# Two blocks of four layers: all modulation tiles of the second and third layer computed in the first layer's feed-forward

## The chip, the cores and the metric

The kernel runs on one core of one Trainium2 chip. The metric is the device time of one execution in microseconds, the median of several runs. The profile is one more execution, taken by the hardware profiler.

## The reference

Two blocks of two layers each work on 256 latent rows and 256 context rows of width 1024. Every layer takes six vectors of 1024 from its condition (shift, scale and gate, twice), normalizes, mixes the rows, adds the result, normalizes again, and ends in a feed-forward with a squared relu:

```python
mod = silu_c @ w_mod[l] + b_mod[l]          # 1024 -> 6 * 1024, for the latents
mod_c = silu_cc @ w_mod[l] + b_mod[l]       # the same weights, for the context
sh1, sc1, g1, sh2, sc2, g2 = split(mod, 6)
...
h = h + g1 * mix
h = h + g2 * (square(relu(modulate(rms_norm(h, norm2_g[l]), sh2, sc2) @ w_ff1[l])) @ w_ff2[l])
if has_ctx_out:
    hc = hc + cg1 * mix_c
    hc = hc + cg2 * (square(relu(modulate(rms_norm(hc, norm2_g[l]), csh2, csc2) @ w_ff1[l])) @ w_ff2[l])
```

The modulation of a layer depends on the condition and the weights alone, so it can be computed at any time before it is used. The second block has the same form with its own condition and weights (`ada_w`), an mLSTM as its first mixer and windowed attention as its second. In the second layer of each block the context ends as keys and values, so its later half needs the latents' modulation only.

## The kernel before

The four layers are numbered 0 to 3 in the code; in words they are the first to the fourth. Activations lie with the channels on the 128 partitions and the rows along the free axis: 512 columns where latents and context go together (layers 0 and 2), 256 in the feed-forward of layers 1 and 3. Matmuls run in three products of rounded high and low parts, so each weight tile is split: ScalarE rounds it to `w_h` (line 1367) and VectorE makes the rest, `w_l` (line 1774, `split_w`). TensorE's products are lines 745 to 747.

Weights come in tiles of 1 MB (128 partitions x 2048 floats) through `ring`, four slots, sent by SP in an order that the program works out beforehand from the order in which VectorE gives slots back (`give_back`, lines 480 to 500). A step of a phase is one weight tile. The feed-forward is two phases of 16 steps: `ff1` (two output units a step; ScalarE takes the relu, line 1349, GpSimd squares, line 2439) and `ff2` (kind `to_h`, source `ff`: eight steps that add up four output units, twice; per step ScalarE rounds a hidden tile, line 1391, and GpSimd makes its low part, line 2424; after eight steps VectorE updates h, line 2155). GpSimd also begins the squares for the next norm in four late steps of ff2 (lines 2404 to 2409).

The modulation is computed by VectorE and TensorE together. A block of 512 outputs takes two weight tiles, the upper and the lower half of the 1024 inputs. `mod_tile` (line 1785) multiplies each of the tile's four rows of chunks by the condition's element on its partition and adds it to an accumulator of 128 x 512, once for each vector: two vectors (latents and context) make 8 operations a tile, one vector (latents alone; `mod_vectors`: blocks 4 to 11 of layers 1 and 3) makes 4 (lines 1802 and 1804). When both halves are in, `mod_unit` on TensorE transposes the accumulator into PSUM banks 6 and 7 (line 850, eight or four transposes), behind the step's matmuls, after waiting for VectorE's sums of the block before; `mod_columns` on VectorE (line 1812) then sums the 128 partial products (line 1826) and adds the bias. The accumulator is `bias`, one buffer, so a new block may begin only when the last one is transposed.

`make_plan` lays out which step computes which tiles. Keys are (layer, block, half). Before, the first layer's feed-forward takes one tile in each of its 32 steps: blocks 10 and 11 of layer 0, all of layer 1, blocks 0 and 1 of layer 2. The second layer's takes 14 tiles, one in every second step, each spread over two steps (`spread`): blocks 2 to 8 of layer 2. The third layer's `m_in` takes block 9, and its feed-forward the remaining 28 tiles. The last tile of the first layer's feed-forward is late: it is worked off between the final updates of h, and its sum is taken in the next layer's first projection.

VectorE's order in a step is: the tile (`mod_tile`), the split of the next step's weights, and at the end of the step, when TensorE has transposed, the sum of the columns. A split waits for TensorE's end of the step before, since `w_h` and `w_l` have two buffers; TensorE's step waits for its split.

Of the kernel before, what the change touches and what calls it, by code (L numbers as in the profile page):

```python
# [8 lines left out]
ALU = mybir.AluOpType  # L9
# [3 lines left out]
P = 128  # L13
D = 1024
KC = D // P
# [38 lines left out]
def make_plan():  # L54
# [3 lines left out]
    bank_of, nth = [], []  # L58
    n = dict(s=0, u=0, x=0, norm=0, nrm=0, sq=0, sq7=0, head=0, mu=0, turn=0)
    used = [0] * 4  # L60
# [10 lines left out]

    def phase(kind, tiles=(), units=0, mods=(), per=1, at=None, splits=0, extra=None, banks=(0, 1, 2, 3), halves=(), spread=False, **kw):
        ph = dict(kind=kind, norm=n["norm"], head=n["head"], x=n["x"], s=n["s"], u=n["u"], mu=n["mu"], **kw)
        mods = list(mods)
        steps, rest = [], None
        for i, e in enumerate(tiles):
            st = dict(i=i, s=n["s"] if e is not None else None, u=n["u"], units=e or 0, mods=[], modu=None, modkey=None, parts=[], late=False,
                      half=i in halves, extra=(extra or {}).get(i, ()))
            n["s"] += e is not None
            add_units((e or 0) + len(st["extra"]), banks)  # L80
            if at is None or i in at:
                st["mods"], mods = mods[:per], mods[per:]
            st["parts"] = [(key, range(2 if spread else 4)) for key in st["mods"]]
            if rest is not None:
                st["parts"].append((rest, range(2, 4)))
            rest = st["mods"][-1] if spread and st["mods"] else None
            full = [key for key, ks in st["parts"] if key[2] and ks[-1] == 3]
# [4 lines left out]
        assert not mods and rest is None  # L92
        add_units(units, banks)
        n["x"] += splits
        ph.update(steps=steps, end=n["u"])
        if kind == "to_h":
            hunits[:] = [st["u"] + c for st in steps for c in range(st["units"])]
        if kind == "norm":
            ph["hunits"] = list(hunits)


            ph["squares"] = {0: "first", 4: "joined"}.get(n["norm"], "layer")
            ph["sq"], ph["sq7"], ph["nrm"] = n["sq"], n["sq7"], n["nrm"]
            n["nrm"] += KC * ph["passes"]
# [13 lines left out]
    for layer in range(4):  # L118
# [34 lines left out]

        spread = layer == 1
        in_ff1, at1, in_ff2, at2 = {
            0: (blocks(0, 10, 12) + blocks(1, 0, 6), range(16), blocks(1, 6, 12) + blocks(2, 0, 2), range(16)),
            1: (blocks(2, 2, 5) + [(2, 5, 0)], range(1, 15, 2), [(2, 5, 1)] + blocks(2, 6, 9), range(0, 14, 2)),
            2: (blocks(2, 10, 12) + blocks(3, 0, 6), range(16), blocks(3, 6, 12), range(12)),
            3: ((), (), (), ())}[layer]
        phase("ff1", tiles=(2,) * 16, mods=in_ff1, at=at1, spread=spread, **base)  # L160
        phase("to_h", tiles=((0,) * 7 + (4,)) * 2, splits=16, mods=in_ff2, at=at2, spread=spread, src="ff", gate=5, name="ff2", **base)
        if layer == 0:
            phases[-1]["steps"][-1]["late"] = True
        if layer == 3:
            phase("norm", final=True, which=2, width=LAT, passes=1, **base)
            n["norm"] += 1
    return phases, bank_of, nth


def build(nc, io):  # L170
    plan, bank_of, nth = make_plan()
    ctx = ExitStack()
    with ctx:
# [46 lines left out]
        den = sb("den", [P, 2, 2, 2])  # L220
        acc = bias
        second_acc = big[:, 0:2, :]
# [263 lines left out]
        for ph in plan:  # L486
            if ph["kind"] == "norm" and not ph["final"]:
                give_back(split_raw[ph["s"]])
                give_back(split_raw[ph["s"] + 1])
            for st in ph["steps"]:  # L490
                after = None if st["s"] is None else split_raw.get(st["s"] + 1)
                if split_before_mods(ph, st):
                    give_back(after)
                for key, ks in st["parts"]:
                    if ks[-1] == 3:
                        give_back(mod_raw[key])
                give_back(after)

# [115 lines left out]
        mod_unit_of = {st["modkey"][:2]: st["modu"] for ph in plan for st in ph["steps"] if st["modkey"]}  # L614
        mod_before = {}
        before = None
        for ph in plan:
            for st in ph["steps"]:
                for key in st["mods"]:
                    if key[2] == 0 and before is not None and key[:2] != (0, 3):  # L620
                        mod_before[key] = before
                if st["modu"] is not None and st["modkey"] not in by_pe:
                    before = st["modu"]

        late_step = next(st for ph in plan for st in ph["steps"] if st["late"])

        def acc_of(key):
            return second_acc if key[:2] == (0, 3) else acc

# [707 lines left out]
        def _(act):  # L1337
# [75 lines left out]
            for ph in plan:  # L1413
# [166 lines left out]
                elif kind == "m_in":  # L1580
                    for i, st, u in steps_of(ph):
# [9 lines left out]
                        if i == 5:  # L1591
# [155 lines left out]
        def _(dve):  # L1747
# [36 lines left out]

            def mod_tile(key, st, last, ks=range(4)):

# [25 lines left out]
            def mod_columns(st):  # L1812
# [18 lines left out]
                if b in (3, 9):  # L1831
                    which = 0 if b == 3 else 1
                    vg = (V_N1, V_N2)[which]
                    step(ins)
                    out = gain[:, which, :, 0:nv]
# [3 lines left out]
                ins.then_inc(s_mcol, 1)  # L1839

            def steps_of(ph):
# [53 lines left out]
            def scaled(ph, j):  # L1895
# [7 lines left out]
                for s, c in parts:  # L1903
                    ins = V.scalar_tensor_tensor(out=nrm[:, j % 2, c], in0=h[:, k, c],  # L1904
                                                 scalar=gain[:, ph["which"], k, s:s + 1],
                                                 in1=rs[:, c], op0=ALU.mult, op1=ALU.mult)
# [66 lines left out]
            for ph in plan:  # L1973
                kind, u = ph["kind"], ph["u"]
                cols = ph.get("cols")
                if kind == "mod0":
                    b1, b0, b2, b3 = ph["steps"]
                    for key in b1["mods"]:
                        mod_tile(key, b1, [None, None])
                    mod_tile(b3["mods"][0], b3, [None, None])  # L1980
                    mod_columns(b1)
                    mod_tile(b3["mods"][1], b3, [None, None])
                    mod_columns(b0)
# [4 lines left out]
                elif kind == "norm":  # L1988
# [4 lines left out]
                    if ph["squares"] == "joined":  # L1993
                        dve.wait_ge(s_mcol, mod_unit_of[2, 3] + 1)
                        step(V.tensor_tensor(gain[:, 0, :, 0], gain[:, 0, :, 0], vec[:, V_FIN:V_FIN + KC], ALU.mult))
                        dve.wait_ge(s_rctx, 1)
# [144 lines left out]
                elif kind == "to_h":  # L2141
# [8 lines left out]
                    for i, st, u in steps_of(ph):  # L2150
                        for j in range(st["units"]):
# [15 lines left out]
                            if st["late"]:  # L2167
                                key = st["parts"][-1][0]
                                last = [None, None] if j == 0 else last
                                mod_tile(key, st, last, range(j, j + 1))  # L2170
                elif kind == "ff1":
# [466 lines left out]
```

## Time and profile before

| | |
|---|---|
| median of 3 runs | 2269.53 us (2269.21 to 2269.83) |
| profiled execution | 2270.17 us, span 2268.4 us |
| TensorE busy | 2165.1 us, 95% of the span |
| VectorE busy | 1642.1 us, 72% |
| ScalarE busy | 886.1 us, 39% |
| GpSimd busy | 716.1 us, 32% |
| mean granted TensorE clock | 0.98 |

The span is the time from the first to the last instruction of the profiled execution. The profile names the engines PE (TensorE), DVE (VectorE), ACT (ScalarE), POOL (GpSimd) and SP (SyncE). Matmul durations overlap in a pipeline, so the distance between starts says more than the duration of one. The granted clock has two levels, 1.2 and 2.4 GHz; its mean over a stretch is shown as a share of the higher one.

### The profile page before, as it was taken

What the parts mean: (1) busy time and instruction counts of PE and PEld (TensorE: products, weight loads), DVE (VectorE), ACT (ScalarE), POOL (GpSimd) and SP (SyncE); (2) the same over time, 40 slices, a digit from 0 to 9 for tenths busy, and PEclk for the clock granted to TensorE, in tenths of its full rate; (3) what the DMA queues carried; (4) which work ended last, traced back from release to release, by engine and by line L of the source; (5) the groups of instructions that cost most, each with busy time, mean ns of one, the idle gap of its engine ahead of it and who ended that gap; (6) DMA issues with size and microseconds to landing.
All of it is one profiled execution on the core that took longest, in us unless ns stands there. A gap on an engine that the chain in (4) does not pass through costs nothing.

```text
span 2268.4 us, 31329 instructions
## 1 busy us (share of the span) xinstructions
PE 2165.1 (95%) x12512; PEld 1826.2 (81%) x12512; DVE 1642.1 (72%) x2368; ACT 886.1 (39%) x1345; POOL 716.1 (32%) x455
## 2 busy tenths in 40 slices
PE   6999999999999989998998899999999999999997
PEld 3887777788888778898987787777888887859997
DVE  6565667997768995767999876768877684685443
ACT  3323333222333342444443446753223333364453
POOL 0000210232344620212454373333333455213344
PEclk9999999999999999999998999999999999999999
DMA  9432234455555463354765542123655553514552
GB/s 327 138 102 75 66 97 163 149 169 183 192 195 188 167 201 103 120 169 147 254 231 174 161 149 84 66 75 98 199 185 190 184 190 86 122 38 138 178 186 75
DMA packets 268024, 341.14 MB, mean 150 GB/s; under 512 B 31056, under 2 KB 181464, under 8 KB 267624
## 3 DMA queue, kind: packets, MB, share of 16 engines
q1 hardware_dynamic: 266704, 334.92, 46.0%
q10 hardware_dynamic: 1176, 4.23, 0.6%
q8 instruction: 99, 1.62, 0.3%
q14 instruction: 45, 0.37, 0.1%
HBM read 338.04 MB, written 1.08 MB: 150 GB/s over the span
## 4 chain that ended last, share of the span: by engine, by line
PE 81%; DVE 10%; issue 4%; ACT 3%; POOL 2%; DMA 1%; SPq 0%; DVEq 0%; ACTq 0%; POOLq 0%
PE PS L745 23%; PE PS L747 22%; PE PS L746 22%; DVE bias L1804 3%; DVE w_l L1774 3%; PE PS L850 1%; PE PS L795 1%; PE PS L796 1%; PE PS L800 1%; PE PS L1168 1%; PE PS L985 1%; DVE work L1904 1%; PE PS L994 1%; PE PS L1008 1%; POOL a_l L2424 1%
## 5 line engine op out<-in xcount | busy, mean ns | idle before, releaser
L745 PE MATMUL PS<-a_h,w_h 128*128 128x512 f32 (+1 forms) x2624 | 910.9, 347 | 29.2 <-DVE w_l L1774 20.2
L746 PE MATMUL PS<-a_l,w_h 128*128 128x512 f32 (+1 forms) x2624 | 897.7, 342 | 0.0
L747 PE MATMUL PS<-a_h,w_l 128*128 128x512 f32 (+1 forms) x2624 | 897.6, 342 | 0.0
L1774 DVE TENSOR_TENSOR w_l<-ring,w_h 128x1024 fp32r<-128x1024 f32 (+1 forms) x416 | 580.3, 1436 | 172.5 <-ACT w_h L1367 171.7
L1367 ACT ACTIVATE w_h<-ring 128x1024 fp32r<-128x1024 f32 (+1 forms) x416 | 409.0, 1033 | 526.6 <-PE PS L747 523.5
L745 PEld LDWEIGHTS PS<-a_h,w_h 128*128 128x128 f32 x2624 | 502.3, 191 | 115.8 <-issue 32.0
L747 PEld LDWEIGHTS PS<-a_h,w_l 128*128 128x128 f32 x2624 | 502.2, 191 | 56.6
L746 PEld LDWEIGHTS PS<-a_l,w_h 128*128 128x128 f32 x2624 | 502.6, 192 | 53.0
L1804 DVE SCALAR_TENSOR_TENSOR bias<-ring,silu,bias 128x512 f32<-128x512 f32 x518 | 452.5, 924 | 4.2 <-DMA ring<-in_w_mod 0.5
L2424 POOL TENSOR_TENSOR a_l<-hid,a_h 128x2048 fp32r<-128x2048 f32 (+1 forms) x60 | 228.2, 3804 | 253.1 <-ACT a_h L1391 253.1
L2439 POOL TENSOR_TENSOR hid<-hid 128x256 f32<-128x256 f32 (+1 forms) x128 | 171.0, 1338 | 409.4 <-ACT hid L1349 409.4
L1349 ACT ACTIVATE hid<-PS 128x512 f32<-128x512 f32 (+1 forms) x136 | 67.1, 498 | 360.5 <-PE PS L747 345.9
L1826 DVE TENSOR_REDUCE mod<-PS 128x4 f32<-128x512 f32 x76 | 49.6, 685 | 133.4 <-PE PS L850 133.3
L2469 POOL TENSOR_TENSOR bias<-windows,aux 128x256 f32<-128x256 f32 x32 | 29.5, 946 | 312.5 <-PE PS L850 166.6
L745 PE MATMUL PS<-m_h,w_h 128*128 128x512 f32 (+1 forms) x320 | 109.3, 341 | 1.8 <-DVE m_l L2332 1.1
L1349 ACT ACTIVATE big<-PS 128x256 f32<-128x256 f32 (+1 forms) x90 | 40.5, 464 | 175.4 <-PE PS L747 167.2
L747 PE MATMUL PS<-m_h,w_l 128*128 128x512 f32 (+1 forms) x320 | 107.8, 337 | 0.0
L746 PE MATMUL PS<-m_l,w_h 128*128 128x512 f32 (+1 forms) x320 | 107.8, 337 | 0.0
L745 PE MATMUL PS<-w_h,a_h 128*128 128x256 f32 x336 | 97.2, 289 | 1.7 <-DVE w_l L1774 1.7
L746 PE MATMUL PS<-w_l,a_h 128*128 128x256 f32 x336 | 95.0, 283 | 0.0
L747 PE MATMUL PS<-w_h,a_l 128*128 128x256 f32 x336 | 95.0, 283 | 0.0
L1391 ACT ACTIVATE a_h<-hid 128x2048 fp32r<-128x2048 f32 (+1 forms) x60 | 88.4, 1473 | 0.0
(221 smaller groups left out, 2564.2 us busy)
## 6 DMA issues: line engine op xcount, KB each, us to landing
ring<-in_w_ff SPq DMA_DIRECT2D x64, 1024.0 KB, 5.5
ring<-in_ffn_w SPq DMA_DIRECT2D x64, 1024.0 KB, 5.4
ring<-in_w_mod SPq DMA_DIRECT2D x48, 1024.0 KB, 5.2
ring<-in_ada_w SPq DMA_DIRECT2D x48, 1024.0 KB, 5.2
ring<-in_w_in SPq DMA_DIRECT2D x42, 1024.0 KB, 5.4
ring<-in_mlstm_w_in SPq DMA_DIRECT2D x12, 1024.0 KB, 6.0
ring<-in_w_o SPq DMA_DIRECT2D x8, 1024.0 KB, 5.4
ring<-in_w_attn_out SPq DMA_DIRECT2D x4, 1024.0 KB, 5.9
```

What stands on the lines that cost most here:

```text
L745: nc.tensor.matmul(out, stat[0], mov[0], start=start, stop=False, **kw)
L746: nc.tensor.matmul(out, stat[0], mov[1], start=False, stop=False, **kw)
L747: return nc.tensor.matmul(out, stat[1], mov[0], start=False, stop=stop, **kw)
L1349: nc.scalar.activation(out, PS[0:m, bank_of[u], src_cols], func, **kw).then_inc(s_free[bank_of[u]], 1)
L1367: nc.scalar.activation(w_h[:, n % 2, c], raw[:, c], ACT.Copy).then_inc(s_wh, 1)
L1391: nc.scalar.activation(hidden_pair(g)[0][:, :, 0:cols], hid[:, 4 * (g % 8):4 * (g % 8) + 4, 0:cols], ACT.Copy).then_inc(s_xh, 1)
L1774: V.tensor_tensor(w_l[:, n % 2, c], ring[:, slot_of[split_raw[n]], c], w_h[:, n % 2, c].bitcast(F32), ALU.subtract).then_inc(s_wl, 1)
L1804: ins = V.scalar_tensor_tensor(out=out, in0=w[:, k, :], scalar=sc, in1=out, op0=ALU.mult, op1=ALU.add)
L1826: ins = V.tensor_reduce(sums[:, :, v], PS[:, 6 + v, :].rearrange("p (c n) -> p c n", n=P), AX_X, ALU.add)
L2424: nc.gpsimd.tensor_tensor(lo, hid[:, 4 * (g % 8):4 * (g % 8) + 4, 0:cols], hi.bitcast(F32), ALU.subtract).then_inc(s_xl, 1)
L2439: nc.gpsimd.tensor_tensor(x, x, x, ALU.mult).then_inc(s_ff, 1)
L2469: ins = nc.gpsimd.tensor_tensor(bias[:, a, c].rearrange("p (i c) -> p i c", i=4), shifted, aux[:, A_MASK + LAT * qt:A_MASK + LAT * qt + LA ...
```

## The change

The tiles of blocks 10 and 11 of layer 0, all of layer 1 and blocks 0 to 9 of layer 2, until now spread over the first layer's feed-forward, the second layer's feed-forward and `m_in`, are all computed in the first layer's feed-forward: 48 tiles in 32 steps, 1, 2, 2 and 1 per step. Blocks of two vectors and of one vector are interleaved: in every four steps two blocks of two vectors (blocks 10 and 11 of layer 0, 0 to 3 of layer 1, 0 to 9 of layer 2) and one of one vector (4 to 11 of layer 1). The last four steps of ff2 take 2, 2, 1 and 1. A second tile of a step comes after the split.

Three accumulators are used in turn: `bias` and the two last buffers of `work`. In this phase a block is transposed at the end of the step after the one that completed it, and its columns are summed one step later still, after the split of that step. The last step of ff1 sums at its end as before. `gain` gets a second copy, since the scales of layer 2 are now computed while those of layer 1 are in use. The parts that spread a tile over two steps go away. ScalarE's wait in `m_in` before it loads decay rows into `bias` is for the blocks before the phase.

```diff
+    two, one = blocks(0, 10, 12) + blocks(1, 0, 4) + blocks(2, 0, 10), blocks(1, 4, 12)
+    shared = [key for g in range(8) for key in two[4 * g:4 * g + 2] + one[2 * g:2 * g + 2] + two[4 * g + 2:4 * g + 4]]
...
-            phase("m_in", tiles=(1,) + (2,) * 4 + (4,), halves=(0,), mods=blocks(2, 9, 10), at=(3, 4), **base)
+            phase("m_in", tiles=(1,) + (2,) * 4 + (4,), halves=(0,), **base)
...
-        spread = layer == 1
-        in_ff1, at1, in_ff2, at2 = {
-            0: (blocks(0, 10, 12) + blocks(1, 0, 6), range(16), blocks(1, 6, 12) + blocks(2, 0, 2), range(16)),
-            1: (blocks(2, 2, 5) + [(2, 5, 0)], range(1, 15, 2), [(2, 5, 1)] + blocks(2, 6, 9), range(0, 14, 2)),
-            2: (blocks(2, 10, 12) + blocks(3, 0, 6), range(16), blocks(3, 6, 12), range(12)),
-            3: ((), (), (), ())}[layer]
-        phase("ff1", tiles=(2,) * 16, mods=in_ff1, at=at1, spread=spread, **base)
-        phase("to_h", tiles=((0,) * 7 + (4,)) * 2, splits=16, mods=in_ff2, at=at2, spread=spread, src="ff", gate=5, name="ff2", **base)
+        in_ff1, in_ff2, per1, per2 = {
+            0: (shared[:24], shared[24:], [1, 2, 2, 1] * 4, [1, 2, 2, 1] * 3 + [2, 2, 1, 1]),
+            2: (blocks(2, 10, 12) + blocks(3, 0, 6), blocks(3, 6, 12), 1, [1] * 12 + [0] * 4)}.get(layer, ((), (), 1, 1))
+        lag = range(16) if layer == 0 else ()
+        phase("ff1", tiles=(2,) * 16, mods=in_ff1, per=per1, lag=lag, **base)
+        phase("to_h", tiles=((0,) * 7 + (4,)) * 2, splits=16, mods=in_ff2, per=per2, lag=lag[:15], src="ff", gate=5, name="ff2", **base)
...
             full = [key for key in st["mods"] if key[2]]
+            if i in lag:
+                full, n["carried"] = n["carried"], full
...
-        gain = sb("gain", [P, 2, KC, 2])
+        gain = sb("gain", [P, 2, 2, KC, 2])
...
-        acc = bias
+        ff_acc = (bias, work[:, 4, :].rearrange("p (v n) -> p v n", v=2), work[:, 5, :].rearrange("p (v n) -> p v n", v=2))
...
+            return ff_acc[shared.index(key) // 2 % 3 if key in shared else 0]
...
-                            act.wait_ge(s_mcsum, ph["steps"][4]["modu"] + 1)
+                            act.wait_ge(s_mcsum, ph["mu"])
...
             def steps_of(ph):
+                lag = ph["layer"] == 0 and (ph["kind"] == "ff1" or ph.get("src") == "ff")
                 for i, st in enumerate(ph["steps"]):
                     if split_before_mods(ph, st):
                         split_w(st["s"] + 1)
-                    for key, ks in st["parts"] if not st["late"] else ():
-                        last = [None, None] if ks[0] == 0 else last
-                        mod_tile(key, st, last, ks)
+                    for key in st["mods"][:1] if not st["late"] else ():
+                        mod_tile(key, [None, None])
                     split_w(st["s"] + 1)
+                    if behind:
+                        mod_columns(behind.pop())
+                    for key in st["mods"][1:]:
+                        mod_tile(key, [None, None])
                     yield i, st, st["u"]
-                    if not st["late"]:
+                    if lag and i < 15:
+                        behind.append(st)
+                    elif not st["late"]:
                         mod_columns(st)
```

## Rows read from the trace of the kernel before

**Rows 1.** Busy us (and instructions) of each engine in stretches of the span, clock, DMA, GB/s.

```profile
444.05:627.50 183.45, 183.38 (x821) 151.53 (x822) 144.71 (x192) 54.78 (x76) 57.63 (x32) 0.98 0.55 181
627.50:811.60 184.10, 179.56 (x805) 147.38 (x803) 156.94 (x143) 59.72 (x48) 94.55 (x28) 1.00 0.49 167
1063.20:1278.90 215.70, 196.02 (x1524) 191.93 (x1524) 208.36 (x215) 87.46 (x111) 104.57 (x69) 0.95 0.62 203
...
2076.80:2256.90 180.10, 177.88 (x1465) 176.01 (x1463) 77.41 (x68) 85.53 (x108) 76.49 (x61) 1.00 0.48 152
...
1120.00:1160.00 40.00, 38.50 (x321) 38.22 (x320) 39.33 (x43) 18.61 (x27) 17.51 (x15) 1.00 0.79 264
```

**Rows 2.** TensorE's waits, 1063 to 1279 us: who for whom, total us, times, longest.

```profile
PE PS L745 <- DVE w_l L1774: 15.6, 12, 2.6
PE PS L745 <- POOL a_l L2424: 2.3, 2, 1.9
PE PS L745 <- DVE h L2155: 1.6, 1, 1.6
```

**Rows 3.** Chain that ended last, block transposes: start us, us, what.

```profile
514.68 0.87 PE PS L850 x8
...
537.33 0.87 PE PS L850 x8
...
650.12 0.44 PE PS L850 x4
```

**Rows 4.** VectorE in order of time, ff1 of the first layer: start us, us.

```profile
515.59 1.29 DVE L1826 TENSOR_REDUCE mod<-PS 128x4 f32<-128x512 f32 x2 [4.97 <-PE PS L850]
...
517.00 0.88 DVE L1802 TENSOR_SCALAR bias<-ring,silu 128x512 f32<-128x512 f32 x2
517.80 4.06 DVE L1804 SCALAR_TENSOR_TENSOR bias<-ring,silu,bias 128x512 f32<-128x512 f32 x6
521.77 2.35 DVE L1774 TENSOR_TENSOR w_l<-ring,w_h 128x1024 fp32r<-128x1024 f32 x2
524.04 6.96 DVE L1804 SCALAR_TENSOR_TENSOR bias<-ring,silu,bias 128x512 f32<-128x512 f32 x8
```

**Rows 5.** VectorE in order of time, the first layer's ff2, one-vector blocks.

```profile
650.60 0.69 DVE L1826 TENSOR_REDUCE mod<-PS 128x4 f32<-128x512 f32 x1 [6.48 <-PE PS L850]
...
651.40 0.49 DVE L1802 TENSOR_SCALAR bias<-ring,silu 128x512 f32<-128x512 f32 x1
651.93 2.33 DVE L1804 SCALAR_TENSOR_TENSOR bias<-ring,silu,bias 128x512 f32<-128x512 f32 x3
654.17 6.76 DVE L1774 TENSOR_TENSOR w_l<-ring,w_h 128x1024 fp32r<-128x1024 f32 x2
660.86 3.10 DVE L1804 SCALAR_TENSOR_TENSOR bias<-ring,silu,bias 128x512 f32<-128x512 f32 x4
```

**Rows 6.** GpSimd in order of time, the first layer's ff1 and ff2.

```profile
521.72 3.31 POOL L2439 TENSOR_TENSOR hid<-hid 128x512 f32<-128x512 f32 x1 [5.28 <-ACT hid L1349]
...
538.05 1.04 POOL L2439 TENSOR_TENSOR hid<-hid 128x512 f32<-128x512 f32 x1 [3.88 <-ACT hid L1349]
...
607.01 4.64 POOL L2424 TENSOR_TENSOR x_l<-hid,x_h 128x2048 fp32r<-128x2048 f32 x1
...
654.11 4.61 POOL L2424 TENSOR_TENSOR a_l<-hid,a_h 128x2048 fp32r<-128x2048 f32 x1 [5.53 <-ACT a_h L1391]
```

**Rows 7.** VectorE in order of time, late in the first layer's ff2.

```profile
774.39 2.35 DVE L1774 TENSOR_TENSOR w_l<-ring,w_h 128x1024 fp32r<-128x1024 f32 x2
...
799.12 4.62 DVE L1774 TENSOR_TENSOR w_l<-ring,w_h 128x1024 fp32r<-128x1024 f32 x4
```

**Rows 8.** VectorE in order of time, update of h at the end of ff2.

```profile
803.66 0.86 DVE L2155 SCALAR_TENSOR_TENSOR h<-PS,mod,h 128x256 f32<-128x256 f32 x2
```

**Rows 9.** TensorE's waits, 630 to 804 us.

```profile
PE PS L745 <- DVE w_l L1774: 4.5, 2, 3.0
```

**Rows 10.** TensorE in order of time, block transposes in the third layer's m_in.

```profile
1336.73 1.09 PE L850 MATMUL PS<-ident,bias 128*128 128x128 f32 x8
```

More of the change, by code:

```diff
@@ L58, in make_plan @@
     bank_of, nth = [], []
-    n = dict(s=0, u=0, x=0, norm=0, nrm=0, sq=0, sq7=0, head=0, mu=0, turn=0)
+    n = dict(s=0, u=0, x=0, norm=0, nrm=0, sq=0, sq7=0, head=0, mu=0, turn=0, carried=[])
     used = [0] * 4
@@ L70, in add_units, with phase @@
             n["u"] += 1
-    def phase(kind, tiles=(), units=0, mods=(), per=1, at=None, splits=0, extra=None, banks=(0, 1, 2, 3), halves=(), spread=False, **kw):
+    def phase(kind, tiles=(), units=0, mods=(), per=1, at=None, splits=0, extra=None, banks=(0, 1, 2, 3), halves=(), lag=(), **kw):
         ph = dict(kind=kind, norm=n["norm"], head=n["head"], x=n["x"], s=n["s"], u=n["u"], mu=n["mu"], **kw)
         mods = list(mods)
-        steps, rest = [], None
+        steps = []
+        count = (lambda i: per[i]) if isinstance(per, list) else (lambda i: per if at is None or i in at else 0)
         for i, e in enumerate(tiles):
-            st = dict(i=i, s=n["s"] if e is not None else None, u=n["u"], units=e or 0, mods=[], modu=None, modkey=None, parts=[], late=False,
+            st = dict(i=i, s=n["s"] if e is not None else None, u=n["u"], units=e or 0, mods=[], modu=None, modkey=None, late=False,
                       half=i in halves, extra=(extra or {}).get(i, ()))
@@ L80, in phase @@
             add_units((e or 0) + len(st["extra"]), banks)
[L81 to L87, printed above, removed]
+            st["mods"], mods = mods[:count(i)], mods[count(i):]
+            full = [key for key in st["mods"] if key[2]]
+            if i in lag:
+                full, n["carried"] = n["carried"], full
+            assert i in lag or not n["carried"]
             if full:
@@ L91, in phase @@
             steps.append(st)
-        assert not mods and rest is None
+        assert not mods
         add_units(units, banks)
@@ L166, in make_plan @@
             n["norm"] += 1
-    return phases, bank_of, nth
+    return phases, bank_of, nth, shared
 def build(nc, io):
-    plan, bank_of, nth = make_plan()
+    plan, bank_of, nth, shared = make_plan()
     ctx = ExitStack()
@@ L491, in build @@
                 after = None if st["s"] is None else split_raw.get(st["s"] + 1)
[L492 to L497, printed above, removed]
+                for t in ([after] if split_before_mods(ph, st) else []) + [mod_raw[key] for key in st["mods"][:1]] + [
+                        after] + [mod_raw[key] for key in st["mods"][1:]]:
+                    give_back(t)
         slot_of, follows, holder = [], [], [None] * SLOTS
@@ L614, in build, with acc_of @@
         mod_unit_of = {st["modkey"][:2]: st["modu"] for ph in plan for st in ph["steps"] if st["modkey"]}
-        mod_before = {}
-        before = None
+        def acc_of(key):
+            if key[:2] == (0, 3):
+                return second_acc
+            return ff_acc[shared.index(key) // 2 % 3 if key in shared else 0]
+        mod_before, users = {}, []
         for ph in plan:
@@ L619, in build @@
                 for key in st["mods"]:
[L620 to L623, printed above, removed]
+                    if key[2] == 0 and key not in by_pe and key[:2] != (0, 3):
+                        same = [other for other in users if acc_of(other) is acc_of(key)]
+                        if same:
+                            mod_before[key] = mod_unit_of[same[-1][:2]]
+                        users.append(key)
         late_step = next(st for ph in plan for st in ph["steps"] if st["late"])
-        def acc_of(key):
-            return second_acc if key[:2] == (0, 3) else acc
         def mod_vectors(key):
@@ L1783, in split_half, with mod_tile @@
                                 w_h[:, n % 2, c].bitcast(F32), ALU.subtract).then_inc(s_wl, 1)
-            def mod_tile(key, st, last, ks=range(4)):
+            def mod_tile(key, last, ks=range(4)):
                 layer, b, half = key
@@ L1834, in mod_columns @@
                     step(ins)
-                    out = gain[:, which, :, 0:nv]
+                    out = gain[:, layer % 2, which, :, 0:nv]
                     step(V.tensor_scalar(out, m[:, 24 * which + 8:24 * which + 16, 0:nv], 1.0, None, ALU.add))
@@ L1839, in mod_columns @@
                 ins.then_inc(s_mcol, 1)
+            behind = []
             def steps_of(ph):
+                lag = ph["layer"] == 0 and (ph["kind"] == "ff1" or ph.get("src") == "ff")
                 for i, st in enumerate(ph["steps"]):
@@ L1904, in scaled @@
                     ins = V.scalar_tensor_tensor(out=nrm[:, j % 2, c], in0=h[:, k, c],
-                                                 scalar=gain[:, ph["which"], k, s:s + 1],
+                                                 scalar=gain[:, ph["layer"] % 2, ph["which"], k, s:s + 1],
                                                  in1=rs[:, c], op0=ALU.mult, op1=ALU.mult)
@@ L1978, in _ @@
                     for key in b1["mods"]:
-                        mod_tile(key, b1, [None, None])
-                    mod_tile(b3["mods"][0], b3, [None, None])
+                        mod_tile(key, [None, None])
+                    mod_tile(b3["mods"][0], [None, None])
                     mod_columns(b1)
-                    mod_tile(b3["mods"][1], b3, [None, None])
+                    mod_tile(b3["mods"][1], [None, None])
                     mod_columns(b0)
@@ L1994, in _ @@
                         dve.wait_ge(s_mcol, mod_unit_of[2, 3] + 1)
-                        step(V.tensor_tensor(gain[:, 0, :, 0], gain[:, 0, :, 0], vec[:, V_FIN:V_FIN + KC], ALU.mult))
+                        step(V.tensor_tensor(gain[:, 0, 0, :, 0], gain[:, 0, 0, :, 0], vec[:, V_FIN:V_FIN + KC], ALU.mult))
                         dve.wait_ge(s_rctx, 1)
@@ L2167, in _ @@
                             if st["late"]:
-                                key = st["parts"][-1][0]
                                 last = [None, None] if j == 0 else last
-                                mod_tile(key, st, last, range(j, j + 1))
+                                mod_tile(st["mods"][0], last, range(j, j + 1))
                 elif kind == "ff1":
```

## The prediction, made before the changed kernel was run

> **What bounds the kernel now.** I read the busy time of the engines stage by stage first. The windows were cut at events of the trace: the first layer's two feed-forward stages (ff1 from its first matmul, ff2 to its last), and, for the second and the fourth layer, the stretch from the first hidden evacuation to the last update of h. In the first layer's ff1 TensorE is full, 183.38 of 183.45 us, in its ff2 179.56 of 184.10, with VectorE at 79% and 85% [rows 1]. The second layer's feed-forward has half the columns and 14 modulation tiles; VectorE is busy there for 208.36 of 215.70 us while TensorE loses 20 us. The fourth layer's, with the same tiles and widths and no modulation, takes 180.10 us at a VectorE load of 77.41 [rows 1]. So the second layer's feed-forward is bound by VectorE and the first layer's by TensorE.
>
> Next the waits of TensorE in the second layer's stretch: 15.6 us in 12 waits for the low half of the weights (w_l, VectorE), 3.9 us for others [rows 2]. This closes the account: idle 19.5, seven transposes of a two-vector block at 0.87 [rows 3] 6.1, and a mean granted clock of 0.95, that is a tenth of the 215.7 us at 1.2 GHz instead of 2.4, 10.8 us; together 36.4 against a difference of 35.6 us.
>
> A TensorE step of the first layer comes from the chain: block transposes at 514.68 and 537.33 are two steps apart, 22.65 us, and take 0.87, so a step is 10.89 us without them; a one-vector block's transposes take 0.44 [rows 3].
>
> **The change part by part.** It moves 16 tiles with 128 VectorE operations (and one tile load each on SP's queue) out of the second layer's feed-forward (14) and the third layer's m_in (2) into the first layer's feed-forward. There a group of four steps then holds four half blocks of two vectors and two of one vector, instead of four.
>
> *Prices of VectorE.* From the steady two-step cycle of ff1 [rows 4]: a column sum of two vectors 515.59 to 517.00, 1.41; the first half of a two-vector block 517.00 to 521.77, 4.77 (its last six operations 0.66 each, so a second half of eight is 5.3); both halves of a split 521.77 to 524.04, 2.27. From ff2 [rows 5]: column sum of one vector 0.80; halves of a one-vector block 2.77 and 3.10. A block of two vectors is then 10.07, of one 5.87. VectorE's own work in a group after the change: 2 x 10.07 + 5.87 + 4 x 2.27 + 2 x 1.41 + 0.80 = 38.7 us. TensorE's four steps with their transposes: 4 x 10.89 + 2 x 0.87 + 0.44 = 45.7. By these alone it fits.
>
> *What GpSimd adds.* In ff2 GpSimd makes the low part of the hidden tile in one long operation per step. The split that began at 654.17 beside GpSimd's 4.61 us operation [rows 6] took 6.76 instead of 2.35, so VectorE stood for 4.4 us [rows 5]. The same holds for the accumulations: in the two ff2 steps where VectorE never rested, 774.39 to 799.12 [rows 7], 24.73 us went by; one two-vector block, two splits and a column sum are 16.0, and the rest is 8.7, twice 4.35. In ff1 the eight accumulations from 524.04 took 6.96 instead of 5.3 [rows 4] beside two GpSimd squares, of which the first, from 521.72, is shown: 0.8 each, where a square beside a mere PSUM read takes 1.04 [rows 6].
>
> The Trainium skill, page "SBUF — State Buffer", section "SBUF: two separate sides", has the rule for it: VectorE (with two inputs in SBUF, as here) and GpSimd take one port pair under an exclusive lock, and the loser blocks for a whole instruction. It speaks against this change, and the trace agrees with 4.4 us lost to an operation of 4.61. By the lock four steps of ff2 take 38.7 + 4 x 4.4 = 56.3 us; by a shared bandwidth, at half the loss, they would take 47.5 and the whole come to some 2250.
>
> *ff1 after.* Own 38.7 and eight squares at 0.8, 6.4: 45.1 against 45.7. TensorE still sets the pace; if a square cost all of its 1.04, 47.0, 1.3 us a group over, 5 in all. What TensorE gains in work: eleven blocks transposed (seven of two vectors, four of one, 7.85 us) instead of eight (6.1): +1.75.
>
> *ff2 after.* Its 16 tiles of two vectors and 8 of one, before 4 and 12. Sum over VectorE up to the last split: seven two-vector blocks and one first half (the last half stays at the end, as now) 75.3; four one-vector blocks 23.5; 15 splits 34.1; column sums 8 x 1.41 + 4 x 0.80 = 14.5; the four updates of h in the middle at 0.86 [rows 8] 3.4: 150.8 us. GpSimd's 15 long operations at 4.4 are 66, seven squares for the next norm at 0.8, 5.6. In all 222.4, against 174 us that TensorE needs for 16 steps. Column sums and updates read PSUM; of these 17.9 us GpSimd may use some: I take 5 off (bounds 0 and 17.9): 217.4. Sums turned a step later bring a wait: TensorE transposes a block at the end of a step only when the columns before it are summed, and VectorE now sums them after the next split; behind that wait stand the next step's matmuls. In mid-stage the spare time of TensorE hides it; at the last step it puts 1.4 (sum) and 0.4 (transposes) on the path. Then the last step, 10.9: 230.1 us instead of 184.1, +46.0.
>
> *Between them.* The last column sum of ff1 is not put off, and GpSimd's first long operation, 4.64 [rows 6], falls into ff1's last two steps, where VectorE has no more than some 2 us in hand: +3, bounds 0 and 8. The first layer: 1.75 + 3 + 46.0 = +50.8, and the 4.5 us that TensorE waits in ff2 today [rows 9] are in the 184.1.
>
> *What comes back.* The second layer's feed-forward becomes like the fourth's: 215.70 - 180.10 = 35.6. It keeps GpSimd's context squares and VectorE's weighted squares, which the fourth lacks: -1.5 (bounds 0 and 5, a third of a microsecond in each of 16 steps). In m_in TensorE is full and loses only the eight transposes, 1.09 [rows 10]. Back: 35.2.
>
> *At no cost.* The three accumulators: a block takes the buffer of three blocks ago, transposed at least one step earlier. Loads: 2.5 MB in an 11.4-us step is 230 GB/s, while the stretch at 1120 us moved 264 [rows 1]; a slot is needed again after three other tiles, never under 9.5 us of VectorE work (a split, a column sum and both halves of a one-vector block). SP's waits follow VectorE's order; behind the last of them stand the second layer's tables, asked for when the stage ends, as now. The doubled gain buffer moves no data. The last block now ends in a scale block, two tiny operations more in the second layer's first projection, where TensorE is full; without that cover less than one column sum. ScalarE's wait in m_in is for a sum long done.
>
> **Sum.** +50.8 - 35.2 = +15.6. The profiled execution took 2270.17 us, 0.64 above the median of the runs and 1.8 above its span: 2285.8 as profiled, 2285 as a median.
>
> **Rivals.**
> (a) GpSimd's operations find gaps in VectorE's work, and the first layer stays with TensorE: transposes +1.75 in ff1, +5.2 in ff2 (12 blocks, 8.7, instead of 7, 3.5), the 4.5 us of waits there gone, 35.2 back: -32.8, 2237; at half the loss up to 2250. For it: own work of 38.7 in 45.7. Against it: 774 to 799 us, where the two add up to a tenth. It decides if a long operation costs VectorE under 1.8 us in the saturated state, (45.7 - 38.7) / 4.
> (b) Half of it: the operations fall mostly on the PSUM reads, ff2 +33 and no loss between the stages, +35 in the first layer: 2269, no change. That needs all 17.9 us of such reads to lie beside GpSimd; against it, in the cycle of 774 to 799 none did.
> (c) Worse: TensorE idles some 3 us in each 14-us step, the granted clock falls as in the second layer today (0.95, a tenth of the time), and a step at 1.2 GHz, 21.8 us, outlasts VectorE's 14. With four such steps of 16 that is +30 more at most; and ff1 over by 5. 2300 to 2315. Against: ff2 today has waits up to 3.0 us [rows 9] at 1.00 [rows 1].
> (d) The change does not do what it says: the second layer stays short of the fourth's pace, since GpSimd's low part is late (2.3 us today [rows 2]). At 20 back instead of 35: 2300.
>
> **Chances and range.** The forecast, slower by 4 to 28 us, 0.70; (a) 0.09; (b) 0.08; (c) 0.08; (d) 0.05. The likeliest is 2285. Bounds of the terms together: low 1.75 + 0 + 33 - 36.7 = -2, high 1.75 + 5 + 8 + 51 - 31.7 = +34; a tenth at each end left out gives 2271 to 2300. Faster by over 0.2% (4.5 us, about what a measurement of this kernel can tell from no change) 0.10, within it 0.09, slower 0.81.
>
> **What the profile after would show.** ff1 still full on TensorE with VectorE near 98%; ff2 with VectorE at 95% or more, splits some 14 us apart and about 45 us of idle TensorE, waiting for w_l and bias; the second layer's feed-forward near 181 us with VectorE below half busy and the clock at 1.00. I am wrong if in ff2 VectorE still rests, if long GpSimd operations lie beside accumulations that keep their 0.66 us, or if the second layer's stretch stays over 190.

## The result and the profile after

The changed kernel takes 2294.43 us (median of 4 runs, 2293.2 to 2296.47); the kernel before, run beside it, 2269.68 (2269.21 to 2271.77). The ratio is 1.0107, 95% interval 1.0092 to 1.0121: some 25 us slower. The profiled execution took 2296.47 us, with a span of 2294.6, 26.2 more than before.

Busy time in the stages of [rows 1] (engines in the order PE, PEld for TensorE's weight loads, DVE, ACT, POOL, then clock, DMA share, GB/s): the first layer's ff1, its ff2, and the stretch of the second layer's feed-forward, here from 1121 us on.

```profile
442.64:641.75 199.11, 188.05 (x841) 155.22 (x842) 185.05 (x247) 59.25 (x80) 46.04 (x33) 0.97 0.63 205
641.75:871.95 230.20, 195.72 (x848) 160.34 (x847) 225.92 (x242) 55.49 (x45) 92.58 (x27) 0.91 0.51 174
1121.00:1307.14 186.14, 184.13 (x1513) 181.84 (x1511) 87.52 (x83) 87.84 (x113) 82.76 (x69) 1.00 0.51 156
```

ff2 took 230.20 us with VectorE busy for 225.92 of them, so VectorE sets its pace; TensorE is idle for 34 us and its clock is 0.91. The second layer's feed-forward lost its bound: VectorE is busy for less than half of the stretch and the clock is 1.00. From its first hidden evacuation to the last update of h (1126.35 to 1306.66) it took 180.31 us, and 215.13 before. ff1 is the surprise: 199.11 us instead of 183.45, though VectorE is busy for only 185.05 of them.

The account, after minus before, with the cuts of [rows 1]: start -1.4, ff1 +15.7, ff2 +46.1, between ff2 and the second layer's feed-forward +2.6, that feed-forward -34.8, the rest -2.0: 26.2 in all. Up to ff1 the two kernels do the same work, so the -1.4 is scatter: in the nine traces of this case ff1's first matmul begins anywhere between 441.48 and 445.49.

TensorE's waits in ff2 (who for whom, total us, times, longest), which answer to [rows 9]:

```profile
PE PS L848 <- DVE mod L1828: 34.5, 5, 10.6
```

All are at a block's transposes, behind the column sum of the block before.

VectorE in four steps of ff2 and a little beyond (start, us, what, count; in brackets the idle time before). These rows answer to [rows 5, 7].

```profile
692.74 2.35 DVE L1772 TENSOR_TENSOR w_l<-ring,w_h 128x1024 fp32r<-128x1024 f32 x2
695.01 1.28 DVE L1824 TENSOR_REDUCE mod<-PS 128x4 f32<-128x512 f32 x2
696.32 3.14 DVE L1828 TENSOR_TENSOR mod<-mod,vec 128x8 f32<-128x8 f32 x1
...
704.15 2.35 DVE L1772 TENSOR_TENSOR w_l<-ring,w_h 128x1024 fp32r<-128x1024 f32 x2
...
714.40 2.36 DVE L1772 TENSOR_TENSOR w_l<-ring,w_h 128x1024 fp32r<-128x1024 f32 x2 [1.78 <-ACT w_h L1365]
...
717.99 3.83 DVE L1828 TENSOR_TENSOR mod<-mod,vec 128x8 f32<-128x8 f32 x1
...
728.13 6.76 DVE L1772 TENSOR_TENSOR w_l<-ring,w_h 128x1024 fp32r<-128x1024 f32 x2
734.82 0.87 DVE L1800 TENSOR_SCALAR work<-ring,silu 128x512 f32<-128x512 f32 x2
735.61 13.90 DVE L1802 SCALAR_TENSOR_TENSOR work<-ring,silu,work 128x512 f32<-128x512 f32 x14
749.43 2.35 DVE L1772 TENSOR_TENSOR w_l<-ring,w_h 128x1024 fp32r<-128x1024 f32 x2
```

And GpSimd's long operations in the same time:

```profile
692.95 6.49 POOL L2429 TENSOR_TENSOR a_l<-hid,a_h 128x2048 fp32r<-128x2048 f32 x1 [3.33 <-ACT a_h L1389]
717.20 4.60 POOL L2429 TENSOR_TENSOR a_l<-hid,a_h 128x2048 fp32r<-128x2048 f32 x1 [17.76 <-ACT a_h L1389]
728.98 4.83 POOL L2429 TENSOR_TENSOR a_l<-hid,a_h 128x2048 fp32r<-128x2048 f32 x1 [7.18 <-ACT a_h L1389]
739.86 5.13 POOL L2429 TENSOR_TENSOR a_l<-hid,a_h 128x2048 fp32r<-128x2048 f32 x1 [6.05 <-ACT a_h L1389]
```

From the split at 692.74 to the one at 749.43, four steps, 56.7 us go by; the lock's sum was 56.3. Each long operation is paid once: the one of 728.98 by the split (6.76 instead of 2.35), that of 739.86 by the fourteen accumulations (13.90, where fourteen at 0.66 are 9.2), those of 692.95 and 717.20 by the tiny addition of the bias after a column sum (3.14 and 3.83; alone it takes 0.17). That is 15.7 us for the four where the prediction had 17.6, and VectorE rested 1.78 us before the split of 714.40, so a part of the nearness is luck.

**Where ff1 lost its time.** ScalarE's hidden evacuations (the relu that takes an output unit out of PSUM), two a step, mark the time of ff1's steps. First the kernel before, then the one after, from the end of the second step to the beginning of the fifth:

```profile
468.83 0.60 ACT L1349 ACTIVATE hid<-PS 128x512 f32<-128x512 f32 x1 [4.84 <-PE PS L747]
475.73 0.60 ACT L1349 ACTIVATE hid<-PS 128x512 f32<-128x512 f32 x1 [4.41 <-PE PS L747]
481.17 0.60 ACT L1349 ACTIVATE hid<-PS 128x512 f32<-128x512 f32 x1 [4.84 <-PE PS L747]
...
492.06 0.60 ACT L1349 ACTIVATE hid<-PS 128x512 f32<-128x512 f32 x1 [4.85 <-PE PS L747]
498.39 0.60 ACT L1349 ACTIVATE hid<-PS 128x512 f32<-128x512 f32 x1 [3.84 <-PE PS L747]
```

```profile
467.20 0.60 ACT L1347 ACTIVATE hid<-PS 128x512 f32<-128x512 f32 x1 [4.84 <-PE PS L745]
478.79 0.58 ACT L1347 ACTIVATE hid<-PS 128x512 f32<-128x512 f32 x1
479.76 0.60 ACT L1347 ACTIVATE hid<-PS 128x512 f32<-128x512 f32 x1 [0.40 <-PE PS L745]
...
491.53 0.60 ACT L1347 ACTIVATE hid<-PS 128x512 f32<-128x512 f32 x1 [4.84 <-PE PS L745]
506.07 0.60 ACT L1347 ACTIVATE hid<-PS 128x512 f32<-128x512 f32 x1 [11.84 <-PE PS L745]
```

The first gap, 11.6 us instead of 6.9, is ScalarE's alone: the next evacuation follows after 1 us, and both kernels are there 12.3 to 12.6 us after the first row. The last gap, 14.5 us instead of 6.3, stays. From the first two evacuations on, the first seven gaps add up to 49.5 us after and 40.2 before, 9.3 lost; the other 23 to 131.5 against 129.2, and that 2.3 is about the price of three more transposed blocks. So from the fifth step on ff1 did run at TensorE's pace. VectorE at the entry, after:

```profile
454.65 0.88 DVE L1800 TENSOR_SCALAR bias<-ring,silu 128x512 f32<-128x512 f32 x2
455.44 11.91 DVE L1802 SCALAR_TENSOR_TENSOR bias<-ring,silu,bias 128x512 f32<-128x512 f32 x14
467.27 2.35 DVE L1772 TENSOR_TENSOR w_l<-ring,w_h 128x1024 fp32r<-128x1024 f32 x2
469.54 1.26 DVE L1800 TENSOR_SCALAR work<-ring,silu 128x512 f32<-128x512 f32 x1
470.84 5.54 DVE L1802 SCALAR_TENSOR_TENSOR work<-ring,silu,work 128x512 f32<-128x512 f32 x7
477.96 2.36 DVE L1772 TENSOR_TENSOR w_l<-ring,w_h 128x1024 fp32r<-128x1024 f32 x2 [1.58 <-ACT w_h L1365]
480.24 2.44 DVE L1800 TENSOR_SCALAR work<-ring,silu 128x512 f32<-128x512 f32 x2
482.61 11.18 DVE L1802 SCALAR_TENSOR_TENSOR work<-ring,silu,work 128x512 f32<-128x512 f32 x14
493.71 2.35 DVE L1772 TENSOR_TENSOR w_l<-ring,w_h 128x1024 fp32r<-128x1024 f32 x2
495.98 1.28 DVE L1824 TENSOR_REDUCE mod<-PS 128x4 f32<-128x512 f32 x2
```

and TensorE, waiting for that column sum at the second block's transposes:

```profile
491.10 0.39 PE L745 MATMUL PS<-a_h,w_l 128*128 128x512 f32 x1
497.61 1.09 PE L848 MATMUL PS<-ident,work 128*128 128x128 f32 x4 [6.12 <-DVE mod L1828]
498.35 0.78 PE L743 MATMUL PS<-a_h,w_h 128*128 128x512 f32 x1
```

VectorE normalizes until 454.65, 12 us after TensorE's first matmul at 442.64, and has the tiles of the first two steps still before it. Before the change the entry was as late, but VectorE made it up, and at 492.94 it rested 4.33 us:

```profile
456.85 11.90 DVE L1804 SCALAR_TENSOR_TENSOR bias<-ring,silu,bias 128x512 f32<-128x512 f32 x14
...
492.94 1.29 DVE L1826 TENSOR_REDUCE mod<-PS 128x4 f32<-128x512 f32 x2 [4.33 <-PE PS L850]
```

With six tiles in the first four steps it can't. The column sum of the first block, transposed at 479.56, stands behind 13.5 us of accumulations and a split.

### The profile page after: what moved, and what is told of

Read it like the earlier page. It is cut to its first block, busy times and chain, and to the rows that moved or that the text cites. A ratio compares the mean times of both kernels' runs of the same rounds, so it can differ in the third digit from the quotient of the medians.

```text
span 2294.6 us, 31313 instructions
## 1 busy us (share of the span) xinstructions
PE 2169.0 (95%) x12512; PEld 1828.3 (80%) x12512; DVE 1617.2 (70%) x2368; ACT 886.0 (39%) x1345; POOL 668.3 (29%) x455
## 4 chain that ended last, share of the span: by engine, by line
PE 75%; DVE 14%; issue 4%; ACT 3%; POOL 2%; DMA 1%; SPq 0%; DVEq 0%; ACTq 0%; POOLq 0%
PE PS L743 21%; PE PS L745 20%; PE PS L744 20%; DVE work L1802 4%; DVE w_l L1772 3%; DVE bias L1802 2%; POOL a_l L2429 1%; DVE work L1910 1%; PE PS L848 1%; PE PS L793 1%; PE PS L1166 1%; PE PS L798 1%; PE PS L794 1%; PE PS L983 1%; ACT w_h L1365 1%
## 5 line engine op out<-in xcount | busy, mean ns | idle before, releaser
L1772 DVE TENSOR_TENSOR w_l<-ring,w_h 128x1024 fp32r<-128x1024 f32 (+1 forms) x416 | 553.2, 1371 | 285.0 <-ACT w_h L1365 282.9
L2444 POOL TENSOR_TENSOR hid<-hid 128x256 f32<-128x256 f32 (+1 forms) x128 | 145.7, 1141 | 437.3 <-ACT hid L1347 437.3
L1802 DVE SCALAR_TENSOR_TENSOR bias<-ring,silu,bias 128x512 f32<-128x512 f32 x350 | 269.1, 827 | 2.4 <-DMA ring<-in_w_mod 0.5
L1802 DVE SCALAR_TENSOR_TENSOR work<-ring,silu,work 128x512 f32<-128x512 f32 x168 | 157.0, 978 | 3.2
L1824 DVE TENSOR_REDUCE mod<-PS 128x4 f32<-128x512 f32 x76 | 49.5, 683 | 73.8 <-PE PS L848 73.6
```

The costliest lines, as they stand in the source:

```text
L1772: V.tensor_tensor(w_l[:, n % 2, c], ring[:, slot_of[split_raw[n]], c], w_h[:, n % 2, c].bitcast(F32), ALU.subtract).then_inc(s_wl, 1)
L1802: ins = V.scalar_tensor_tensor(out=out, in0=w[:, k, :], scalar=sc, in1=out, op0=ALU.mult, op1=ALU.add)
L1824: ins = V.tensor_reduce(sums[:, :, v], PS[:, 6 + v, :].rearrange("p (c n) -> p c n", n=P), AX_X, ALU.add)
L2444: nc.gpsimd.tensor_tensor(x, x, x, ALU.mult).then_inc(s_ff, 1)
```

## The experiments

Theory A, in the first four experiments, holds the sum of VectorE's and GpSimd's work to be the bound of ff2; in the two with the light entry it holds VectorE's late arrival to be the loss of ff1. What each experiment set against it stands in its expectation. Each ratio is to the kernel before, run on the same chip. The stages are cut here where ff1's last evacuation begins: cut so, the kernel before has 183.6 us in ff1 and 183.8 in ff2, the changed kernel 194.95 and 234.4.

**Sum first.** In a step the column sum put off is taken ahead of the split.

```diff
-                    split_w(st["s"] + 1)
                     if behind:
                         mod_columns(behind.pop())
+                    split_w(st["s"] + 1)
```

> The changed kernel with one move: VectorE sums the columns of the step before ahead of the split instead of behind it. Theory A (capacity: in the first layer's ff2 VectorE's own work and GpSimd's long operations add up on their shared way into SBUF): ff2 stays within 4 us of its 230 us and the whole loses 2 to 5 us, from the one wait in ff1's first steps and the tail; TensorE's waits are as long as before and only change their name, from the column sum to w_l. Theory B (order: the sums that stand behind the split hold TensorE's transposes, and the 44 us of waits on column sums are lost by this order): those waits go, and the whole falls by 35 to 44 us, to some 2255.

Measured: 2292.67 us (2285.27 to 2295.45, 4 runs), 1.0091 (1.0071 to 1.0112), not separable from the change itself. ff1 192.5, ff2 232.2. In ff2, cut so, TensorE's 38.0 us of waiting for the column sum became 19.6 for the sum, 8.8 for GpSimd's low part and 4.4 for `w_l` and h: the wait loses 5.2 us and for the rest changes its name (32.8). The order is not the cause of the 45 us.

**No delay.** Sums at the end of their own step again; tiles and accumulators as changed.

```diff
-        lag = range(16) if layer == 0 else ()
+        lag = ()
...
-                lag = ph["layer"] == 0 and (ph["kind"] == "ff1" or ph.get("src") == "ff")
+                lag = False
```

> The changed kernel without the delay: a block is transposed at the end of the step that completes it and summed at the end of that step, as before the change; placement of the tiles and the three accumulators stay. Theory A (capacity): ff2 stays within 8 us of 230; ff1 loses 5 to 20 us, since VectorE again stands until TensorE has ended a step and its work (45 of 45.7 us in four steps) has no room for that; the whole 2295 to 2315. Theory B (order): the wait for late sums is gone, 20 us or more come back, 2275 or less.

Measured: 2288.35 us (2287.8 to 2290.78, 4 runs), 1.0080 (1.0065 to 1.0095). Neither theory foresaw it: ff2 is nearly the same, 232.0 instead of 234.4, but ff1 takes 188.2 instead of 194.95. The intervals of this ratio and of the change's own overlap a little, so the stages carry the reading. The first seven gaps take 43.0 us instead of 49.5. So in ff1 the delay itself did harm, at the entry.

**Short low part.** GpSimd's long operation of the first layer's ff2 works on 64 columns of each row group instead of 512.

```diff
+                if ph["layer"] == 0 and g:
+                    cols = 64
```

> The changed kernel with GpSimd's long operation in the first layer's feed-forward cut from 512 to 64 columns for all hidden tiles but the first, so 7 of 8 parts of the low half of the hidden tile are left out there. Theory A (capacity): VectorE's own 38.7 us in four steps fit TensorE's 45.7, ff2 falls from 230 to 184 to 192 us, the whole by 38 to 46 us to some 2252. Theory B (order) and any limit in the loads: less than 8 us.

Measured: 2250.47 us (one run). VectorE in the stretch that answers to the one shown above:

```profile
714.82 0.88 DVE L1800 TENSOR_SCALAR work<-ring,silu 128x512 f32<-128x512 f32 x2
715.61 10.03 DVE L1802 SCALAR_TENSOR_TENSOR work<-ring,silu,work 128x512 f32<-128x512 f32 x14
725.56 2.35 DVE L1772 TENSOR_TENSOR w_l<-ring,w_h 128x1024 fp32r<-128x1024 f32 x2
727.83 1.28 DVE L1824 TENSOR_REDUCE mod<-PS 128x4 f32<-128x512 f32 x2
729.15 0.17 DVE L1828 TENSOR_TENSOR mod<-mod,vec 128x8 f32<-128x8 f32 x1
```

The fourteen accumulations take 10.03 instead of 13.90 and the tiny addition 0.17 instead of 3 to 4. ff2 falls from 234.4 to 189.35 us with every tile of the change still in it. One run is enough for a difference of 40 us. That settles the capacity: GpSimd's operation costs the 45 us.

**Tiles reordered.** The kernel before, with one tile a step as it had, but the 16 of two vectors in ff1 and the 16 of one vector in ff2.

```diff
-            0: (blocks(0, 10, 12) + blocks(1, 0, 6), range(16), blocks(1, 6, 12) + blocks(2, 0, 2), range(16)),
+            0: (blocks(0, 10, 12) + blocks(1, 0, 4) + blocks(2, 0, 2), range(16), blocks(1, 4, 12), range(16)),
```

> The kernel before with the same 32 tiles in the first layer's feed-forward in another order: all 16 of two vectors in ff1 and all 16 of one vector in ff2, one in each step, as before. Theory A (capacity): in ff2 a step then needs 2.3 (split) + 2.9 (tile) + 0.4 (half a column sum) + 4.4 (GpSimd), 10.0 us of TensorE's 11.1, so the waits at the end of ff2 (4.5 us) go and the last steps fall from 12.4 to 11.1 us: 4 to 7 us faster than before, 2263 to 2266. If capacity is not the limit: within 2 us of before.

Measured: 2264.98 us (10 runs, 2260.91 to 2268.03), 0.9975 (0.9965 to 0.9985). ff2 falls from 183.8 to 180.0, as theory A has it (TensorE's waits there fall from 4.5 to 0.9 us), and ff1 rises from 183.6 to 185.6. These two make 1.8 of the 5.1 us by which the span is shorter. Another 2.3 lie in the second layer's feed-forward, whose tiles the edit leaves alone (212.86 instead of 215.13 us, at a clock of 0.98 instead of 0.95), so that the whole fell into 2263 to 2266 is in part luck.

**Light entry.** The changed kernel, with its delay, but one tile in each of the first four steps; block 9 of layer 2 is back in `m_in`, with ScalarE's wait as it was.

```diff
-    two, one = blocks(0, 10, 12) + blocks(1, 0, 4) + blocks(2, 0, 10), blocks(1, 4, 12)
+    two, one = blocks(0, 10, 12) + blocks(1, 0, 4) + blocks(2, 0, 9), blocks(1, 4, 12)
...
-            0: (shared[:24], shared[24:], [1, 2, 2, 1] * 4, [1, 2, 2, 1] * 3 + [2, 2, 1, 1]),
+            0: (shared[:22], shared[22:], [1] * 4 + [1, 2, 2, 1] * 3, [1, 2, 2, 1] * 3 + [2, 2, 1, 1]),
...
```

> The changed kernel, but the first four steps of the first layer's ff1 take 1, 1, 1 and 1 tiles instead of 1, 2, 2 and 1, and the two tiles so freed (block 9 of layer 2) go back to m_in, where they were before the change. Theory A, arrears at the entry: VectorE comes into ff1 some 10 us late from the normalization (its last operation there ends at 454.7, TensorE's first step began at 442.6), the steady state has only 0.6 us to spare in four steps, so the arrears are paid once, in the first six steps (gaps between hidden evacuations of 11.6 and 14.5 us instead of 6.9 and 6.3). With a light first group ff1 falls from 195 to 185 to 187 us, ff2 stays at 232 to 234, the total is 2284 to 2287. Theory B, the steady state or the delayed sums lose a little in every group: ff1 stays at 191 to 195, the total at 2291 to 2296.

Measured: 2287.82 us (2286.52 to 2291.65, 4 runs), 1.0081 (1.0068 to 1.0095); somewhat over what was expected. ff1 187.3 us, ff2 235.3. The first seven gaps take 40.9 us, nearly as before (40.2). The entry cost those 8 us; of the four that are left of ff1's loss, 2.8 are in its last gap, where GpSimd's first long operation falls.

**Light entry, no delay.** The same with `lag = ()` and `lag = False`.

> As the kernel with the light first group, but sums are taken at the end of the step again (no delay). Theory A: the delay cost something only because it met the arrears at the entry; without arrears the two kernels lie within 2 us of each other, both ff1 at 185 to 188. Theory B: the delay costs 4 to 7 us wherever it is, so this kernel is that much faster than the one with the light first group and the delay.

Measured: 2295.42 us (2293.98 to 2297.1, 4 runs), 1.0112 (1.0099 to 1.0126). Against both theories the kernel with the delay is the faster one here, by 7.6 us: without it ff1 takes 189.9 (last gap 10.8 us instead of 8.2) and ff2 237.5. These are 4.8 us; 1.65 lie before ff1, where the two kernels do the same, and the rest has no cause that I can show. So in ff1 the delay costs 6.75 us behind the heavy entry and saves 2.6 behind the light one. That a late VectorE makes the difference fits this, but ff2 speaks against it as a rule: VectorE is busy for 95 to 98% of it in all four kernels, and the delay costs 2.4 us in one pair and saves 2.2 in the other. Why the sign turns is not shown.

**Twenty tiles in ff1.** A version made from these findings: sums at the end of each step, accumulators in turn, two-vector tiles in ff1 (20 in 16 steps, none doubled in the first five), the 16 one-vector tiles in ff2; the second layer keeps 10 of its 14, spread over two steps as before, and `m_in` its two.

```diff
-    two, one = blocks(0, 10, 12) + blocks(1, 0, 4) + blocks(2, 0, 10), blocks(1, 4, 12)
-    shared = [key for g in range(8) for key in two[4 * g:4 * g + 2] + one[2 * g:2 * g + 2] + two[4 * g + 2:4 * g + 4]]
+    shared = blocks(0, 10, 12) + blocks(1, 0, 4) + blocks(2, 0, 4) + blocks(1, 4, 12)
...
-            0: (shared[:24], shared[24:], [1, 2, 2, 1] * 4, [1, 2, 2, 1] * 3 + [2, 2, 1, 1]),
+            0: (shared[:20], shared[20:], [1] * 5 + [2, 1, 1] * 3 + [2, 1], 1),
+            1: (blocks(2, 4, 7) + [(2, 7, 0)], [(2, 7, 1)] + blocks(2, 8, 9), [0, 1] * 7 + [0, 0], [1, 0] * 3 + [0] * 10),
...
```

> A version made from the findings: two-vector tiles only where GpSimd is light. First layer's ff1: 20 two-vector tiles (blocks 10 and 11 of layer 0, 0 to 3 of layer 1 and of layer 2), one each in the first five steps, then four steps with two; its ff2: 16 one-vector tiles, one each; second layer's feed-forward: 10 tiles, spread over two steps as before; m_in keeps its two; sums at the end of each step, accumulators in turn. If VectorE and GpSimd together set the pace (own work in three ff1 steps 33 to 35 us against 34.4 on TensorE, ff2 as in the kernel with the tiles reordered, 180): ff1 185 to 187, ff2 180, second layer's feed-forward 203 to 206, total 2253 to 2258. If two-tile steps lose in themselves, wherever they stand: ff1 190 to 195 and a total of 2260 to 2266.

Measured: 2255.33 us (2251.43 to 2256.77, 5 runs), 0.9933 (0.9919 to 0.9946), faster than both kernels.

```profile
441.50:627.30 185.80, 184.96 (x840) 152.47 (x840) 177.39 (x243) 55.32 (x77) 60.09 (x32) 0.99 0.57 191
627.30:811.40 184.10, 180.86 (x804) 148.85 (x804) 147.62 (x135) 59.69 (x48) 93.66 (x28) 0.99 0.52 177
1065.00:1263.60 198.60, 188.38 (x1508) 185.28 (x1506) 168.96 (x174) 87.05 (x111) 108.58 (x69) 0.97 0.62 199
```

The rows are the first layer's ff1, its ff2 and the second layer's feed-forward. TensorE is full in the first, and 3 and 10 us short of it in the others. ff2 missed its 180 by 4 us: at its start TensorE waits 2.5 us for the accumulation of ff1's last block, which the kernel with the tiles reordered doesn't, and it is busy for 1.6 us longer (180.86 instead of 179.23). The second layer gave back more than its share: 16.7 us for 4 of 14 tiles, and VectorE, now busy there for 168.96 of 198.60 us, no longer has to work through; TensorE's waits for `w_l` are 6.8 us instead of 15.6.

## Why it came out so

**ff2, +46.0 predicted, +46.1 measured.** The mechanism is shown, not only the sum: four steps of 56.7 us, each long operation paid once, and the 45 us gone when it is shortened. Rivals (a) and (b), which needed GpSimd to find gaps, fall: of the four operations shown two (692.95, 717.20) did run beside a column sum's read of PSUM, as (b) would have it, but then the next VectorE operation, a mere 128 x 8, stood until GpSimd's ended. Only what runs beside the sum is given back. Of the fifteen long operations from 641.95 on, seven were paid by such an addition (at 642.50, 662.37, 696.32, 717.99, 753.02, 776.35 and 822.79): 24.5 us in all, 23.3 beyond their own time, where seven at 4.4 are 30.8. So the reads gave back 7.5 us; I had taken off 5, between bounds of 0 and 17.9.

**Which wait.** I expected TensorE to wait for `w_l` and the accumulator. It waited for the column sum, because the delay puts that behind the split. The order only chooses the name, as the first two experiments show. Of the some 45 us of idle TensorE that I expected, 34.5 came as waits; TensorE was also busy for 16 us more than before (195.72 instead of 179.56), at the lower clock and with five more blocks to transpose.

**Rival (c).** The clock did fall to 0.91 in ff2, but VectorE sets the pace there, and the stage came out as its sum.

**The second layer, -34.1 predicted, -34.8 measured.** Nothing of rival (d): it takes 180.31 us and TensorE waits there 1.7 us for GpSimd's low part.

**ff1 and the handover, +4.75 predicted, +15.7 measured.** This is where the sum fell short, and with it the total: 2285 against 2294.4. Three parts, less 0.2 for a shorter way to the first evacuation:
- The handover, +3 predicted, is 4.3 (from the start of ff1's last evacuation to the end of its last transposes, 637.59 to 641.75; before, the cut of 627.50 lies 0.1 us ahead of that evacuation). TensorE waits 3.56 us there for a sum.
- The steady steps are as predicted: +2.3 in 23 gaps, for transposes costed at 1.75.
- The entry, costed at nothing, is +9.3. "Own 38.7 and eight squares at 0.8, 6.4: 45.1 against 45.7. TensorE still sets the pace" compared a steady group with a steady group. VectorE comes in 12 us late, and 0.6 us a group can't make that up; before, with four tiles in a group, it could. The light entry takes it back. The sign that I named, "ff1 still full on TensorE with VectorE near 98%", did not come: both are busy for 93 to 94% of the 199.11 us. The delayed sums were weighed for ff2 alone ("In mid-stage the spare time of TensorE hides it"). In ff1 TensorE has no spare time, and there the delay made the arrears of the entry longer: 49.5 us for the first seven gaps, 43.0 without it, 40.2 before. So 6.5 of the 9.3 us go with the delay.

The total still lies in the range, whose upper end came from other bounds; the entry was in none of them.

## What to carry to other kernels

Work that fits a stage's steady state must also fit its first steps: see when the engine that takes it on comes free from the stage before, and give those steps less. Where VectorE is nearly full, add GpSimd's long operations to its own work as if one engine did both, and put VectorE's work into stages where GpSimd's operations are short. A longer distance between a producer and its consumer can cost as well as save (6.75 and 2.6 us in the same stage here): try it both ways.

## What the runs showed of the hardware

A VectorE operation of 128 x 4 that takes 0.17 us alone took 4.02 behind a column sum, when GpSimd's operation of 4.56 us had begun at 641.95, during the sum's read of PSUM:

```profile
641.78 0.69 DVE L1824 TENSOR_REDUCE mod<-PS 128x4 f32<-128x512 f32 x1 [0.81 <-PE PS L848]
642.50 4.02 DVE L1828 TENSOR_TENSOR mod<-mod,vec 128x4 f32<-128x4 f32 x1
...
707.14 0.17 DVE L1828 TENSOR_TENSOR mod<-mod,vec 128x4 f32<-128x4 f32 x1
```

The sum itself kept its 0.69, and the addition ended with GpSimd's operation (646.52 and 646.51). So it is not bandwidth that is shared, but a turn that is waited for: even so small an operation waits to the end. The Trainium skill, page "SBUF — State Buffer", section "SBUF: two separate sides", says it so (the loser blocks for a whole instruction), and these rows agree. GpSimd waits as well: its operation of 692.95 began 0.21 us after a split and took 6.49 us instead of 4.6, while the split kept its 2.35.

After the wait of 6.12 us at 497.61 TensorE's matmuls came 0.43 us apart (498.92, 499.35) instead of 0.23, and from 502.70 at 0.22 again. The granted clock of the ten microseconds with the wait and of the ten behind them is 0.79 and 0.87, so the 4.35 us from 498.35 to 502.70 ran at 1.2 GHz: some 2.2 us lost on top of the wait. The gap of 14.5 us in ff1 is made of these: 5.4 of work, 6.1 of waiting, 2.2 for the clock, and the transposes.

```profile
498.92 0.63 PE L744 MATMUL PS<-a_l,w_h 128*128 128x512 f32 x1
499.35 0.63 PE L745 MATMUL PS<-a_h,w_l 128*128 128x512 f32 x1
...
502.70 0.39 PE L744 MATMUL PS<-a_l,w_h 128*128 128x512 f32 x1
502.92 0.39 PE L745 MATMUL PS<-a_h,w_l 128*128 128x512 f32 x1
```

The same stretch in windows (columns as in the stages at the beginning):

```profile
490.00:500.00 10.00, 3.88 (x15) 3.04 (x14) 9.97 (x15) 2.60 (x3) 1.04 (x1) 0.79 0.65 231
500.00:510.00 10.00, 10.00 (x40) 8.13 (x40) 9.96 (x15) 0.60 (x1) 1.45 (x1) 0.87 0.71 241
```
